# A two-pass hybrid attention and LRU layer: x laid out transposed by the host, attention with a row maximum interleaved with the projection

### Which function is being tuned?

```python
z = x @ W_in + b_in                       # (.., 2048) @ (2048, 4608)
q, k, v, g_attn, x_lru, g_lru = split(z)  # 1024, 256, 256, 1024, 1024, 1024
# attention: 16 heads of 64, 4 kv heads, chunks of 64 frames; a chunk sees itself and 2 chunks before
s = q @ k.T * 0.125 - slope * |qpos - kpos|
m = max(max(s), sink)
p = exp(s - m) / (sum(exp(s - m)) + exp(sink - m))
o = p @ v
# LRU: causal convolution of 4 taps, then gates and a scan along time
xc = conv_b + sum(conv_in[t + j] * conv_w[j] for j in range(4))
r, i = sigmoid(xc @ w_ga + b_ga), sigmoid(xc @ w_gx + b_gx)   # block-diagonal weights
a = exp(-8 * r * softplus(-lam))
h = scan(h = a * h + sqrt(1 - a * a) * i * xc)
u = concat(o * silu(g_attn), h * silu(g_lru))
y = LayerNorm(2 ** 0.25 * x + u @ W_out)
```

### Which lines change?

- x comes from the host in a second, transposed layout (`xt`), is loaded straight into `xT`, and the transposes on TensorE and their copies are gone. The first three blocks of pass 1 are computed together, row by row of x as the rows land (`ko`).
- All 64 sample frames are in pass 2: pass 1 has column groups of 512 and 512, pass 2 of 512, 512 and 64. The output projection has 8 and then 9 tiles.
- The blocks have a new order in which LRU, K, q and gate blocks are mixed. The steps of the LRU chains and of attention are put between half groups of 8 matmuls. Attention begins after the V tiles, with 25 blocks of the pass still to come.
- An attention unit is now 8 heads by one chunk of 64 frames (32 units in pass 1, 36 in pass 2). The queries are on the partitions: bias added to the scores, row maximum, exponential with its sum, scaling by the reciprocal, transposes on TensorE, a copy out of PSUM, and the product with V.
- The LRU square is held under 1 by a new `min`.
- The LRU rows of W_out (`woB`) are loaded once, during pass 1, and stay. The attention rows (`woA`) are loaded at the end of each pass into the LRU's buffers; tiles 0 and 1 of the output projection do their LRU rows first for all four column groups.
- x of pass 2 is loaded during the output projection of pass 1.
- LayerNorm's statistics come from sums accumulated by the additions on DVE and by a square on ACT; `bn_stats` is gone.

```diff
-NCOL = NPP + NS
-NCH = 34
+NCOL = NPP + 2 * NS
+GROUPS = [[(0, 512), (512, 1024)], [(0, 512), (512, 1024), (1024, 1088)]]
+NTILE = [8, 9]
+BLOCKS = ("x0 K0 g0 q0 q1 x1 q2 g1 q3 V x2 K1 q4 g2 x3 q5 q6 g3 x4 q7 a4 g4 x5 a5 a6 g5 x6 a7 a0 g6 x7 a1 g7 a2 a3"
+          .split())
...
+def att_units(p):
+    return [(j, i) for j in range(2) for i in range(16 + 2 * p)]
...
+    def half():
+        if lru:
+            out.append(lru.pop(0))
+        if state["on"]:
+            state["acc"] += natt / slots
+            while state["acc"] >= 1.0 and att:
+                state["acc"] -= 1.0
+                out.append(att.pop(0))
...
+                if gi < 2:
+                    out.append(("ipa", b, gi))
+                    half()
+                    out.append(("ipb", b, gi))
+                    out.append(("ev", b, gi))
+                    half()
+                else:
+                    out += [("ipa", b, gi), ("ipb", b, gi), ("ev", b, gi)]
...
-        def x_tile(p, t):
-            nr, n = rows_of(t), ORD[(p, "x", t)]
-            e.wait_ge(xst_in[t % 3].sem, 16 * (3 * p + t // 3 + 1))
-            for half in range(2):
-                pv = PS[:, 6 + half, :].bitcast(BF16)
-                bank_wait(6 + half)
-                for kk in range(8):
-                    k = half * 8 + kk
-                    ins = e.transpose(pv[:, kk * 128:kk * 128 + nr], xst[0:nr, t % 3, k * 128:(k + 1) * 128],
-                                      identb[0:nr, 0:nr])
-                x_tr.on(ins)
-                free[6 + half] = (x_a if half == 0 else x_d, n)
...
+        def ko():
+            for k in range(16):
+                for i in range(KOUT):
+                    w = wtile(0, i)
+                    if k == 0:
+                        e.wait_ge(wh_in[i].sem, 16)
+                    if k == 8:
+                        e.wait_ge(w_in_s[i].sem, 16)
+                    if i == 0:
+                        e.wait_ge(xT_in[k].sem, 16)
+                    for gi, (lo, hi) in enumerate(GROUPS[0]):
+                        b = PL.bank[(0, WBLK[i], gi)]
+                        ins = e.matmul(PS[:, b, 0:hi - lo], lhsT=w[:, k * 128:(k + 1) * 128], rhs=xT[:, k, lo:hi],
+                                       start=(k == 0), stop=(k == 15))
+                        if k == 15:
+                            ip_done.on(ins)
...
+        def scores(p, n):
...
+            for a in range(2):
+                for gp in range(2):
+                    for h in range(2):
+                        rows = slice(64 * h, 64 * h + 64)
+                        if i < 16:
+                            kt = KT[rows, j, c0 + ko_:c0 + ko_ + nk]
+                        else:
+                            kt = KTs[rows, j, i - 16, :]
+                        ins = e.matmul(PS[64 * gp:64 * gp + c1 - c0, 3 + h, a * 192:a * 192 + nk],
+                                       lhsT=QT[rows, 4 * j + 2 * a + gp, c0:c1], rhs=kt, start=True, stop=True)
+            st_mm.on(ins)
+            free[3] = free[4] = (tt_d, 3 * u + 1)
+
...
+        def turn(p, n):
...
+            for w in range(4):
+                if i >= 16:
+                    e.transpose(pt[:, w * 128:(w + 1) * 128], P[:, u % 2, w, 0:128], identb[:])
+                    ins = e.transpose(pt[0:NS, 512 + w * 128:512 + (w + 1) * 128], P[:, u % 2, w, 128:128 + NS], identb[:])
+                elif i % 2 == 0:
+                    if ko_ == 0:
+                        e.transpose(pt[:, w * 128:(w + 1) * 128], P[:, u % 2, w, 0:128], identb[:])
+                    ins = e.transpose(pt[0:64, 512 + w * 128:512 + (w + 1) * 128], P[:, u % 2, w, 128:192], identb[:])
+                else:
+                    ins = e.transpose(pt[:, w * 128:(w + 1) * 128], P[:, u % 2, w, 64:192], identb[:])
+                    if ko_ == 0:
+                        ins = e.transpose(pt[64:128, 512 + w * 128:512 + (w + 1) * 128], P[:, u % 2, w, 0:64], identb[:])
...
+        def values(p, n):
...
+            for pi, (vt, r0, r1, col) in enumerate(parts):
+                for h in range(2):
+                    kv = 2 * j + h
+                    ins = e.matmul(PS[64 * h:64 * h + 64, 7, 0:256], lhsT=vt[r0:r1, kv * 64:(kv + 1) * 64],
+                                   rhs=PTs[r0:r1, u % 2, col + h * 256:col + (h + 1) * 256],
+                                   start=(pi == 0), stop=(pi == len(parts) - 1))
+            pv_mm.on(ins)
...
+        def exps(p, n):
...
+                ins = e.activation(out=P[:, u % 2, w, ko_:ko_ + nk + 1], in_=ssc[:, u % 2, w, ko_:ko_ + nk + 1],
+                                   func=AF.Exp, scale=0.125, bias=negm[:, u % 2, w:w + 1], accum_out=rsum[:, u % 2, w:w + 1])
+            ex_a.on(ins)
...
+        def biased(p, n):
...
+            k = tt_d.on(e.tensor_tensor(out=here.rearrange("p (h a) k -> p h a k", h=2),
+                                        in0=PS[:, 3:5, 0:384].rearrange("p h (a k) -> p h a k", a=2)[:, :, :, 0:nk],
+                                        in1=bias[:, 4 * j:4 * j + 4, ko_:ko_ + nk].rearrange("p (h a) k -> p h a k", h=2),
+                                        op=ALU.add))
+            e.wait_ge(tt_d.sem, k)
+            k = tt_d.on(e.tensor_reduce(out=nmx[:, u % 2, :], in_=here, axis=AX.X, op=ALU.max, negate=True))
+            e.wait_ge(tt_d.sem, k)
+            tt_d.on(e.scalar_tensor_tensor(out=negm[:, u % 2, :], in0=nmx[:, u % 2, :], scalar=0.125,
+                                           in1=nsk[:, 4 * j:4 * j + 4], op0=ALU.mult, op1=ALU.min))
...
+        def scaled(p, n):
...
+            k = nm_d.on(e.reciprocal(out=rinv[:, u % 2, :], in_=rsum[:, u % 2, :]))
+            e.wait_ge(nm_d.sem, k)
+            for w in range(4):
+                ins = e.tensor_scalar(out=P[:, u % 2, w, ko_:ko_ + nk], in0=P[:, u % 2, w, ko_:ko_ + nk],
+                                      scalar1=rinv[:, u % 2, w:w + 1], scalar2=None, op0=ALU.mult)
+            nm_d.on(ins)
...
+        def p_move(p, n):
...
+            pc_d.on(e.tensor_copy(out=PTs[:, u % 2, :], in_=PS[:, 5 + u % 2, :].bitcast(BF16)))
...
+            elif stage == 9:
+                e.wait_ge(sq_a.sem, k + 1)
+                lr_d.on(e.tensor_scalar(out=mm[:, 0:w], in0=mm[:, 0:w], scalar1=1.0, scalar2=None, op0=ALU.min))
...
+            for t in range(2):
...
+                    y_part(p, t, cg, list(range(8, 16)))
...
+            for cg in range(4):
+                e.wait_ge(woA_in[cg].sem, 16 * (p + 1))
+                for t in range(2):
+                    y_part(p, t, cg, list(range(8)))
+            for t in range(2, NTILE[p]):
+                for cg in range(4):
+                    bank_wait((t % 2) * 4 + cg)
+                    y_part(p, t, cg, list(range(8, 16)) + list(range(8)))
...
+                if p == 0 and nxt in (12, 14, 16, 18):
+                    q = (nxt - 12) // 2
+                    woB_in.on(e.dma_start(out=woB[:, 2 * q:2 * q + 2, :].rearrange("p k n -> p (k n)"),
+                                          in_=wout_d[:, (8 + 2 * q) * 2048:(10 + 2 * q) * 2048]), 16)
...
+            for cg in range(4):
+                if cg == 3:
+                    e.wait_ge(gt_d.sem, PL.gate_end[p])
+                woA_in[cg].on(e.dma_start(out=woA[:, cg, :, :], in_=wo3[:, 0:8, cg * 512:(cg + 1) * 512]), 16)
...
+                e.wait_ge(ip_done.sem, PL.ip_end[0])
+                for k in range(16):
+                    xload(1, k)
...
+                    n = yev_d.on(e.scalar_tensor_tensor(out=part, in0=part, scalar=ALPHA, in1=PS[0:nr, (t % 2) * 4 + cg, :],
+                                                        op0=ALU.mult, op1=ALU.add, accum_out=lnst[0:nr, yb, cg:cg + 1]))
...
-                    n = bn_d.on(e.bn_stats(out=stat[0:nr, yb, cg, :], in_=part))
...
+                ysq_a.on(e.activation(out=PS[0:nr, b:b + 4, :].rearrange("p a b -> p (a b)"), in_=yy[0:nr, yb, :],
+                                      func=AF.Square, bias=lnst[0:nr, yb, 5:6], accum_out=lnst[0:nr, yb, 6:7]))
...
```

More of the change, by code:

```diff
@@ L15 @@
 NS = 32
-NCOL = NPP + NS
-NCH = 34
-LW = NPP + 3 + NS
+NCOL = NPP + 2 * NS
+CTX = 3
+SEG = NS + CTX
+XLW = CTX + NPP + 2 * SEG
 ALPHA = 2.0 ** 0.25
 LN_EPS = 1e-5
[L21 to L43, removed]
@@ new lines, in cols_of @@
+def cols_of(i):
+    return (64 * i, 64 * i + 64) if i < 16 else (NPP + NS * (i - 16), NPP + NS * (i - 16) + NS)
+def att_units(p):
+    return [(j, i) for j in range(2) for i in range(16 + 2 * p)]
+def steps_in(p):
+    out, lru = [], []
+    units = att_units(p)
+    att = []
+    for n in range(len(units) + 1):
+        att += [("A", n), ("B", n)]
+    natt = len(att)
+    after = [b for b in BLOCKS[BLOCKS.index("V") + 1:]]
+    slots = 4 * len(after) - 2
+    state = {"acc": 0.0, "on": False}
+    def half():
[6 more added lines that the diff above has]
+                out.append(att.pop(0))
+    for bi, b in enumerate(BLOCKS):
+        if b == "V":
+            out.append(("loads",))
+            for t in range(NTILE[p]):
```

(106 more changed lines are left out.)

1554 lines of the change are left out of this document (805 added, 749 removed).

### What did one profiled run look like?

How to read it: one execution, slowest core, us unless ns; L and a number is a source line. 1 busy time by engine, 2 the same in 40 slices (tenths; PEclk the granted TensorE clock), 3 DMA queues, 4 the chain that set the end, 5 groups by cost and what they waited for, 6 DMA issues and landing times.

```text
span 1167.9 us, 16820 instructions; the slowest of 8 cores (1143.2 to 1167.9 us)
## 1 busy us (share of the span) xinstructions
PE 964.8 (83%) x5944; PEld 458.7 (39%) x5944; DVE 572.9 (49%) x1049; ACT 413.8 (35%) x619; POOL 59.7 (5%) x110
## 2 busy tenths in 40 slices
PE   0778998988879984799939799988988799589993
PEld 0434554434424351344424346433433334334441
DVE  0200035757567751277761001375756777337776
ACT  0331117676735510121122121557676455011120
POOL 1010000000000020000000100000000000100000
PEclk9989999989979985899968899989999899789997
DMA  9748413333357069443361762333333840943432
GB/s 155 160 67 137 72 29 65 55 54 56 55 99 117 3 106 206 104 162 145 119 159 24 117 104 47 56 55 55 54 56 55 126 74 2 187 102 144 153 145 83
DMA packets 30970, 109.86 MB, mean 94 GB/s; under 512 B 5020, under 2 KB 13980, under 8 KB 25256
## 3 DMA queue, kind: packets, MB, share of 16 engines
q0 software_dynamic: 23008, 66.10, 35.4%
q1 hardware_dynamic: 7880, 42.68, 9.9%
HBM read 157.12 MB, written 18.14 MB: 150 GB/s over the span
## 4 chain that ended last, share of the span: by engine, by line
PE 61%; DMA 13%; ACT 9%; DVE 9%; issue 7%; another core or an unknown queue 1%; POOL 0%; ACTq 0%; DVEq 0%; POOLq 0%; SPq 0%
PE p_PS L374 32%; PE p_PS L505 20%; DMA s_XW<-wout 7%; PE p_PS L417 3%; PE p_PS L461 3%; DMA s_xst<-xp 3%; DMA s_wb<-win 3%; DVE s_mm L751 2%; PE p_PS L476 1%; ACT s_rr L606 1%; ACT s_ii L606 1%; ACT s_ex L631 1%; DVE s_ii L742 1%; DVE s_rr L747 1%; ACT s_mm L618 1%
## 5 line engine op out<-in xcount | busy, mean ns | idle before, releaser
L374 PE MATMUL p_PS<-s_XW,s_wb 128*128 128x512 bf16 (+1 forms) x3264 | 556.2, 326 | 47.2 <-DMA s_wb<-win 16.9
L374 PEld LDWEIGHTS p_PS<-s_XW,s_wb 128*128 128x128 bf16 x3264 | 245.6, 100 | 318.9 <-issue 102.4
L505 PE MATMUL p_PS<-s_XW,s_uT 128*128 128x512 bf16 (+1 forms) x576 | 142.8, 393 | 42.1 <-DMA s_XW<-wout 42.1
L505 PE MATMUL p_PS<-s_woB,s_uT 128*128 128x512 bf16 (+1 forms) x576 | 139.2, 385 | 0.3 <-DVE s_uT L804 0.2
L830 DVE SCALAR_TENSOR_TENSOR s_yy<-s_xr,p_PS 128x512 f32<-128x512 f32 (+1 forms) x72 | 49.0, 681 | 112.4 <-PE p_PS L505 74.7
L505 PEld LDWEIGHTS p_PS<-s_XW,s_uT 128*128 128x128 bf16 (+1 forms) x576 | 57.1, 100 | 115.4 <-issue 51.8
L631 ACT ACTIVATE s_ex<-p_PS 128x512 bf16<-128x512 f32 (+2 forms) x140 | 70.7, 556 | 71.4 <-PE p_PS L461 47.4
L505 PEld LDWEIGHTS p_PS<-s_woB,s_uT 128*128 128x128 bf16 (+1 forms) x576 | 56.9, 99 | 71.9 <-issue 7.5
L700 DVE TENSOR_TENSOR s_V<-p_PS,s_bkv 128x256 bf16<-128x256 f32 x15 | 6.4, 427 | 142.7 <-PE p_PS L417 142.7
L868 POOL DMA_DIRECT2D s_wb<-win x68 | 36.2, 536 | 585.4 <-PE p_PS L374 561.1
L734 DVE SCALAR_TENSOR_TENSOR s_xc<-s_xl,s_cw,s_xc 128x1059 f32<-128x1059 f32 x48 | 63.5, 1323 | 5.3
(11 more groups left out here) (97 smaller groups left out, 842.8 us busy)
## 6 DMA issues: line engine op xcount, KB each, us to landing
s_wb<-win POOLq DMA_DIRECT2D x68, 512.0 KB, 5.2
s_xr<-xp SPq DMA_DIRECT2D x16, 1024.0 KB, 4.9
yp<-s_yy SPq DMA_DIRECT2D x16, 1024.0 KB, 4.0
s_xst<-xp POOLq DMA_DIRECT2D x16, 512.0 KB, 10.4
s_woB<-wout POOLq DMA_DIRECT2D x4, 2048.0 KB, 22.4
s_XW<-wout POOLq DMA_DIRECT2D x8, 1024.0 KB, 33.6
s_wkv<-wkv POOLq DMA_DIRECT2D x2, 2048.0 KB, 27.0
s_stg<-abp SPq DMA_DIRECT2D x1, 2048.0 KB, 29.4
```

The lines of the kernel that those rows point to most:

```text
L374: ins = e.matmul(PS[:, b, 0:hi - lo], lhsT=wb[:, idx % 3, k * 128:(k + 1) * 128], rhs=xT[:, k, lo:hi], start=(k == 0), stop=(k == 15))
L505: ins = e.matmul(PS[0:nr, b, :], lhsT=uT[:, k, c0:c0 + nr], rhs=rhs, start=(ki == 0), stop=(ki == 15))
```

### What were the times without the change?

| what | us |
|---|---|
| time, median of 3 runs (1166.74 to 1167.45) | 1167.13 |
| the profiled execution's own time | 1168.98 |
| its span on the slowest core (core 5) | 1167.9 |
| TensorE matmuls busy | 964.8 (83%) |
| VectorE (DVE) busy | 572.9 (49%) |
| ScalarE (ACT) busy | 413.8 (35%) |
| GpSimd (POOL) busy | 59.7 (5%) |
| TensorE waiting for the attention rows of W_out (DMA) | 42.1 |
| TensorE waiting for ACT ahead of the LRU gate matmuls | 28.0 |
| TensorE waiting for ACT ahead of the score matmuls | 17.8 |

### Faster or slower?

The edit cost 18.4% of the run time.

The changed kernel took 1380.55 us (median of 4, 1378.34 to 1388.49) against 1167.29 us before: a ratio of 1.184, 95% interval 1.181 to 1.187. It is 213 us slower. One of the four executions before (1282.37 us) fell into the chip's slower state, with a lower clock on one die, and the ratio leaves it out.

The account below looks back on a forecast made before the run. TensorE, busy 83% of the span, was taken to bound the kernel: 1167 - 150 saved + 37 smaller attention matmuls + 25 imperfect cover = 1079, less 20 us for the clock, 1059 us; range 995 to 1125.

Parts of the forecast that it names:

- What a unit costs DVE: Attention on DVE: bias 1.0, maximum 0.9, PSUM copy 0.7, four scalings 0.7, small ones 0.5; 3.8 us, 258 over 68 units.
- How DVE's work was weighed: 25 blocks after V: DVE's work as much as TensorE's 225 us, neither fully covering the other; +12 us per pass, 25.
- What attention costs TensorE: Attention's matmuls, cut smaller over 68 units: by their columns about 100 us against 63 before, so +37 us.
- The strongest way to end slower: 25 blocks after V: DVE sets the pace, 5.5 us per unit with waits, +116 us, 1175 us; slower overall 0.09.
- The 20 us of LRU and attention waits that should vanish: TensorE's waits for ACT's tanh (28 us) and attention's exponential (18 us): about half, 20 us, vanishes between half groups.
- W_out, 30 us back: Start of the output projection: LRU rows resident, two tiles of them first; some 15 us back per pass, 30.
- x transposed by the host: TensorE's transposes of x go, about 21 us, and most of the 39 us idle before them, say 35.
- The sample matmuls: Half of the 1088 small sample matmuls on TensorE's path go, about 20 us.
- my 150 us: Total saving predicted on TensorE's path: tile, sample matmuls, transposes and idle, output projection, LRU and attention waits, pass swap.
- the tile: One of 18 output tiles goes from TensorE's path: 64 x 0.215 = 14 us.
- the swap of the passes: The swap between the two passes gives 10 us more.

### Why was the prediction wrong?

The prediction was 1059 us, with a range of 995 to 1125 us, and 0.88 for faster. The kernel took 1380.55 us, 213 us more than before.

**The main cause.** The changed attention takes each unit (8 heads by 64 frames) through six hand-overs between TensorE, DVE and ACT (scores, bias and maximum, exponential, scaling, transposes, copy, product with V), set into one fixed order among the steps of the LRU and of the gates, with each consumer right behind its producer. DVE and ACT then take turns: in the two stretches with attention their busy times make 371 of 376 us and 423 of 419 us. TensorE waits for them, and its clock drops behind such waits (0.85 against 0.93). With the same instructions in an order that puts each hand-over, and DVE's gate step, a step apart, the kernel took 1211.76 us, 169 us less, while the busy times of DVE and ACT in the interleaved stretches stayed the same to some 2 us. With the row maximum left out, 74 us of DVE's work, it took 1306.64 us, 74 us less, although DVE was idle for more than half of the span. With attention left out altogether it took 995.24 us. The order of the steps is thus the cause of 169 of the 213 us, most of the loss but not the whole.

**What a unit costs DVE.** I put 3.8 us, from the rates of forms that were in the trace before. Measured, the rows of one unit add up to 260 us over 68 units, 3.8 us. That term held.

**How DVE's work was weighed.** This is the step that failed: "In the 25 blocks after V, DVE then has 130 us of attention, 85 of LRU and 20 of gates, as much as TensorE's 225 us. Neither covers the other fully there: +12 us in either pass." It set DVE against TensorE as if both ran freely side by side, and left ACT out of the sum, which has 165 and 187 us there. The two stretches took 376 and 419 us: where I allowed 12 us above TensorE's 225 us, it was 151 us in pass 1. DVE's own work was not underestimated: it was busy 206 us there, and I had put 235. With the hand-overs apart they took 289 and 342 us, still above TensorE's work alone. The price of a hand-over has to be read from the order of the steps, not from busy time.

**What attention costs TensorE.** I put 100 us, by the columns of its matmuls at 0.215 us for 512. That was too little. In the trace after, at a granted clock of 1.00, the eight transposes of a unit took 1.32 us (301.83 to 303.15 us), 0.165 us each, where 128 columns make 0.054 us; over the 528 transposes that is 87 us in place of 28. With the hand-overs apart, TensorE was busy 969.7 us, without attention 802.6 us: 167 us for attention, part of it for the lower clock (0.92 against 0.95).

**The strongest way to end slower.** I named DVE as the pace with 5.5 us per unit and its waits, 1175 us. The direction was right, the mechanism half: one unit takes 376/32 = 11.8 us in pass 1 and 419/36 = 11.6 us in pass 2, and it is DVE and ACT together, gates and LRU included, that set it.

**The 20 us of LRU and attention waits that should vanish.** They grew. TensorE waited 28 us ahead of the LRU gates and 18 us ahead of the scores before; after, it waited 129 us ahead of the transposes, 15 us ahead of the product with V and still 28 us ahead of the LRU gates (14 us each for the prompt and for the sample frames). Three half groups of 8 matmuls (some 5 us) are no cover for a chain that takes 11.8 us.

**W_out, 30 us back.** I expected 15 us in each pass at the start of the output projection, because half of W_out is resident and two tiles of that half are done first. It did not come: TensorE waited 42.1 us for the attention rows before and 54.8 us after (25.5 and 34.6 us in pass 1, 16.6 and 20.2 us in pass 2). The rows are asked for only when the last LRU chain has ended, because they lie in the LRU's buffers, and one 1 MB load now lands after 42.4 us instead of 33.6 us. At the same moment four tiles of x, 1 MB each, are asked for instead of one, and in pass 1 x and the first weights of pass 2 as well. That these loads share the bandwidth is argued from the rows (DMA share 1.07 in the 40 us there), not run by itself.

**x transposed by the host.** I put 21 us for the transposes on TensorE and 35 us for the idle time around them. The matmuls went, but not the idle time: the first matmul came at 54.9 us instead of 40.4 us for the projection before. It waited for an identity matrix of 128 by 128 queued behind all of x, which the first three blocks don't use. With this load first, the kernel took 1367.05 us, and the matmuls started at 28 us. I had read the diff's order of loads as "x, then compute" and had not followed the first wait of TensorE.

**The other terms outside attention.** The sample matmuls take 24.0 us busy instead of 39.0 us (15 us, where I put 20). The way from the first output projection to the projection of pass 2, with one tile less (14 us put), no transposes of x and x already loading (10 us put), fell from 183 to 156 us. But the start grew by 14.5 us and the last output projection by 5 us, so all that lies outside the two projection passes became 7 us shorter together. Of my 150 us some 100 belong there (the tile, most of the transposes and their idle time, W_out, the swap of the passes), an estimate from my own terms. About 100 us of the miss of 322 us are therefore not attention's; most of the rest are the 216 us by which the two projection passes grew, where my sum had about none.

**What stays open.** The reordered kernel is still not faster than the one before (1211.76 us against 1180.07 us for the one execution beside it). Attention there costs 1212 - 995 = 217 us, with TensorE busy 167 us more; what it costs the kernel before was not run, so how much of the rest is the larger work of 68 units is not shown. Nor was it run which of the two moves, the steps of the unit or DVE's gate step, gives how much of the 169 us. In that run TensorE waits 56.4 us for DVE to free the two score banks, 65.2 us for W_out and 52.4 us for the identity matrix.

### What carries over to other kernels?

When work is put between the matmuls of a tuned loop, count the hand-overs between engines and where each consumer stands in its engine's order. Two engines that are each busy half of the time can still be the bottleneck together; a hint of it is a pair of large waits of each for the other, but one such wait can be harmless (DVE waited as long for ACT ahead of the gates, 189 us, with attention left out and the kernel at 995 us), and the test is to take work off one of them that looks idle. The cure is distance: a step of another unit between producer and consumer on every hand-over, here without a further buffer. Small matmuls have to be priced by their measured pace and not by their columns. The Trainium skill, "Trainium Architecture — The Big Picture", "What this means for kernel authors", has it that an engine does not block another unless a semaphore stands between them; here semaphores stood everywhere, and the fixed order behind each of them blocked the rest.

### What did the runs show of the hardware?

- An exponential with an accumulated row sum on ACT is two records, 447 ns for 193 elements and 186 ns for reading the accumulator. The 272 reads alone are 50.7 us busy, but they overlap with their neighbours: four exponentials with their reads started 0.43 to 0.46 us apart (308.70, 309.16, 309.59, 310.03 us).
- Eight transposes of bf16 probabilities (128 columns each, with 128 and 64 rows of output by turns) took 1.32 us back to back at a granted clock of 1.00, 0.165 us each; a projection matmul of four times the columns costs 0.215 us.
- A wait costs more than itself. After 5.47 us of waiting, eight matmuls of 512 columns took 3.60 us, against 1.90 us for eight before it. In the interleaved stretch of pass 1 TensorE was idle 94 us and busy 282 us; with the hand-overs apart, the same matmuls, it was idle 35 us and busy 254 us: 59 us of idle time gone, and with it 28 us of busy time, as the granted clock rose from 0.85 to 0.93.
- A change of ACT's function table took 1.28 us, and the exponential began 0.01 us behind it.
